# The last two output-projection tiles in plain float32, with the last three gate tiles interleaved

### Which function is being tuned?

```python
def _layer(x, c, w_ada, b_ada, w_in, w_pool_grp, pool_scale, sinks, w_pool_up, w_attn_up, w_out, ln_g, ln_b):
    mod = jax.nn.silu(c) @ w_ada + b_ada
    shift, scale, gate = jnp.split(mod, 3, axis=-1)
    u = x * (1 + scale[:, None, :]) + shift[:, None, :]
    h = u @ w_in
    ...
    merged = g_pool * (y_pool @ w_pool_up) + g_attn * (y_attn @ w_attn_up)
    out = merged @ w_out
    return _layernorm(DEEPNORM_ALPHA * x + gate[:, None, :] * out, ln_g, ln_b)
```

### What does the change do?

`("out", 3, 2)` joins `WHOLE`: its copy on ScalarE, its subtraction on VectorE and its twelve fp32r products are replaced by four plain float32 matmul calls, and `m_raw` is made twice as wide, by one more copy on ScalarE, to hold the activations for it. The end of the stream was w(3,0), w(3,1), w(3,2), w(3,3), gate tile 45, 46, 47; it becomes w(3,0), w(3,1), gate 45, w(3,2), gate 46, w(3,3), gate 47. On VectorE column 45 now comes ahead of block 2, columns 46 and 47 behind it.

```diff
-WHOLE = ("out", 3, 3)
+WHOLE = (("out", 3, 2), ("out", 3, 3))
...
-STREAM += [("mod", _n) for _n in range(2 * NK + len(GATE_AFTER), 3 * NK)]
+for _n in range(2):
+    STREAM.insert(len(STREAM) - 2 + _n, ("mod", 3 * NK - 3 + _n))
+STREAM.append(("mod", 3 * NK - 1))
...
-        m_raw = arena[:, 8192:8704]
+        m_raw = arena[:, 8192:9216]
...
-                if WEIGHTS[m] == WHOLE:
+                if WEIGHTS[m] in WHOLE:
                     return
...
-                if n == 3:
-                    nc.scalar.mul(m_raw, ps[:, 4 + n % 2], 0.5).then_inc(m_raw_made, 1)
+                if n >= 2:
+                    nc.scalar.mul(m_raw[:, (n - 2) * NB:(n - 1) * NB], ps[:, 4 + n % 2], 0.5).then_inc(m_raw_made, 1)
...
+            mod_column(3 * NK - 3)
             gated(2)
             residual(2)
             statistics(2)
-            for n in range(2 * NK + len(GATE_AFTER), 3 * NK - 1):
-                mod_column(n)
+            mod_column(3 * NK - 2)
             last_mod_column()
...
-                if WEIGHTS[m] == WHOLE:
+                if WEIGHTS[m] in WHOLE:
                     wait_landed(pe, ("w", m))
-                    pe.wait_ge(m_raw_made, 1)
+                    pe.wait_ge(m_raw_made, quarter - 1)
                     for kk in range(KT):
-                        ins = nc.tensor.matmul(ps[:, bank], m_raw[:, kk * P:(kk + 1) * P],
-                                               raw[:, slot(("w", m)), blocks[kk]], start=False, stop=kk == KT - 1)
+                        at = (quarter - 2) * KT + kk
+                        ins = nc.tensor.matmul(ps[:, bank], m_raw[:, at * P:(at + 1) * P],
+                                               raw[:, slot(("w", m)), blocks[kk]], start=False,
+                                               stop=last and kk == KT - 1)
                     ins.then_inc(w_used, 1)
                     continue
```

### What did one profiled run look like?

How to read it: one execution, slowest core, us unless ns; L and a number is a source line. 1 busy time by engine, 2 the same in 40 slices (tenths; PEclk the granted TensorE clock), 3 DMA queues, 4 the chain that set the end, 5 groups by cost and what they waited for, 6 DMA issues and landing times.

```text
span 500.7 us, 4205 instructions; the slowest of 8 cores (494.6 to 500.7 us)
## 1 busy us (share of the span) xinstructions
PE 407.6 (81%) x1640; PEld 263.4 (53%) x1640; DVE 335.9 (67%) x322; ACT 189.9 (38%) x192; POOL 0.2 (0%) x4
## 2 busy tenths in 40 slices
PE   4888875696769559885989899997799989999960
PEld 4733322232223224664767678865577666776630
DVE  0446256444626651795888898878767988887997
ACT  2500000000000003652676654545776565765610
POOL 0000000000000000000000000000000000000000
PEclk9978988888979788999799999999999989999995
DMA  8999999999999999999999999999999999999922
GB/s 218 302 321 340 342 337 336 332 340 330 332 349 333 339 336 338 337 334 334 334 341 330 349 328 338 342 323 340 339 334 344 333 339 336 339 330 342 335 89 84
DMA packets 23347, 160.21 MB, mean 320 GB/s; under 512 B 2848, under 2 KB 2976, under 8 KB 4384
## 3 DMA queue, kind: packets, MB, share of 16 engines
q1 hardware_dynamic: 22464, 157.42, 93.0%
q10 hardware_dynamic: 864, 2.53, 2.0%
HBM read 158.89 MB, written 1.05 MB: 319 GB/s over the span
## 4 chain that ended last, share of the span: by engine, by line
DMA 55%; PE 17%; DVE 16%; ACT 7%; issue 4%; ACTq 1%; SPq 0%; DVEq 0%
DMA raw<-w_in 30%; DMA raw<-w_mod 9%; DMA raw<-w_out 8%; DMA raw<-w_up 8%; DVE lo L496 6%; PE ps L769 5%; ACT hi L336 4%; DVE raw L473 4%; PE ps L781 3%; PE ps L723 3%; PE ps L718 1%; PE ps L719 1%; DVE arena L546 1%; ACT arena L394 1%; PE ps L731 1%
## 5 line engine op out<-in xcount | busy, mean ns | idle before, releaser
L496 DVE TENSOR_TENSOR lo<-raw,hi 128x2048 fp32r<-128x2048 f32 x75 | 171.4, 2289 | 57.4 <-ACT hi L336 56.6
L336 ACT CAST hi<-raw 128x2048 fp32r<-128x2048 f32 x75 | 143.0, 1908 | 108.4 <-DMA raw<-w_in 71.0
L473 DVE CUSTOM_DVE_ANT_0 raw<-raw,c,columns_sb 128x2048 f32<-128x2048 f32 x47 | 110.3, 2347 | 90.7 <-DMA raw<-w_mod 84.3
L769 PE MATMUL ps<-raw,x_in 128*128 128x512 f32 x128 | 81.2, 792 | 44.0 <-DMA raw<-w_in 33.9
L718 PE MATMUL ps<-hi,u_own 128*128 128x512 f32 x236 | 96.4, 408 | 13.9 <-ACT hi L336 13.7
L719 PE MATMUL ps<-hi,u_own 128*128 128x512 f32 x236 | 93.2, 395 | 0.0
L769 PEld LDWEIGHTS ps<-raw,x_in 128*128 128x128 f32 x128 | 30.9, 253 | 87.9 <-DMA raw<-w_in 51.6
L723 PE MATMUL ps<-lo,u_own 128*128 128x512 f32 x236 | 67.3, 407 | 6.7 <-DVE lo L496 6.5
L718 PEld LDWEIGHTS ps<-hi,u_own 128*128 128x128 f32 x236 | 44.8, 190 | 29.1 <-ACT hi L336 12.7
L723 PEld LDWEIGHTS ps<-lo,u_own 128*128 128x128 f32 x236 | 42.4, 190 | 25.9 <-DVE lo L496 18.3
L357 ACT CAST u_own<-x_in 128x128 fp32r<-128x128 f32 x16 | 4.8, 297 | 132.6 <-DVE x_in L513 132.6
(11 more groups left out here) (98 smaller groups left out, 237.6 us busy)
## 6 DMA issues: line engine op xcount, KB each, us to landing
raw<-w_in SPq DMA_DIRECT2D x68, 1024.0 KB, 19.0
raw<-w_mod SPq DMA_DIRECT2D x47, 1024.0 KB, 20.4
raw<-w_up SPq DMA_DIRECT2D x16, 1024.0 KB, 19.6
raw<-w_out SPq DMA_DIRECT2D x16, 1024.0 KB, 19.8
x_in<-xt ACTq DMA_DIRECT2D x4, 512.0 KB, 10.6
arena<-w_grp SPq DMA_DIRECT2D x1, 1024.0 KB, 18.0
raw<-w_mod SPq DMA_DIRECT2D x2, 512.0 KB, 16.1
out<-z SPq DMA_DIRECT2D x4, 256.0 KB, 2.8
```

The lines of the kernel that those rows point to most:

```text
L336: nc.scalar.copy(hi[:, m % HI], raw[:, slot(("w", m))]).then_inc(w_hi, 1)
L473: nc.vector.tensor_tensor_reduce(out=tile, in0=tile, in1=c2[:], scale=0.5, scalar=bias[:, n:n + 1], op0=ALU.mult, op1=ALU.add, accum_out=m ...
L496: nc.vector.tensor_tensor(lo[:, s], raw[:, s], hi[:, m % HI].bitcast(F32), ALU.subtract).then_inc(w_lo, 1)
L769: nc.tensor.matmul(ps[:, bank], u_full[:, k, T:], raw[:, s, n * NB:(n + 1) * NB], start=k == 0, stop=k == NK - 1)
```

### What were the times without the change?

| what | value |
|---|---|
| median of three runs | 503.0 us |
| the profiled execution | 502.51 us |
| its longest span (core 3), shortest (core 2) | 500.7 us, 494.6 us |
| busy share of the span: PE, DVE, ACT | 81%, 67%, 38% |
| DMA over the span | 160.21 MB, mean 320 GB/s |
| chain that ended last: DMA, PE, DVE, ACT | 55%, 17%, 16%, 7% |

### What was expected?

Slots and memory traffic bound the kernel to about 475 us, then VectorE on slowest core 3; its 3.2 us shrinks to 2.4 us there, 0.7 us on core 1. Taking 1.6 us: 503.0 - 1.6 = 501.4 us, range 499.7 to 503.4.

### Faster or slower?

The edit hardly moved the run time (-0.26%).

The changed kernel takes 501.65 us, median of 16 runs (499.97 to 503.48), against 503.0 us before (16 runs beside them). The ratio is 0.9974, with a 95% interval of 0.9961 to 0.9986: faster by 1.35 us, within 0.5%. The profiled execution took 501.21 us; its spans run from 494.4 to 499.3 us, and the slowest core is now core 2.

The account below looks back on a forecast made before the run.

Parts of the forecast that it names:

- Nothing happens ahead of the last tiles.: Up to about 475 us slots and memory traffic set the pace; no byte of that moves, so no change expected there.
- VectorE's bound falls by 3.2 us.: Core 3's end: removing the 2.29 us split and filling the 0.87 us wait puts block 3 at 485.2 us.
- The late landing of w(3,3), its product and its copy keep part of it.: Stream's end: w(3,3) lands about 481.7 us, block 3 about 486.0; 2.4 us gained on core 3, 0.7 on core 1.
- TensorE loses nothing by w(3,2), whose plain product costs about as much as the twelve.: TensorE, tile w(3,2): the plain product costs about as much as the twelve it replaces, so no loss.
- The way to the other side: w(3,3) lands at 484 us, block 3 at 488.2, no gain; 2 us later or scatter, about 504.5; slower by over 0.5%: 0.10.

### Why was the prediction right?

In what follows w(3,2) and w(3,3) are the last two weight tiles, gate tiles 45, 46 and 47 the last three tiles of `w_mod` (47 comes in two halves), block 3 is the last quarter of the output's columns, and the **tail** is the time from the issue of the last gate tile to the start of block 3 on VectorE, mean of the eight cores of one profile.

**The outcome.** Forecast were 501.4 us and no change beyond 0.5%; 501.65 us were measured, 1.35 us less than before (ratio 0.9974, 0.9961 to 0.9986). On another chip the changed kernel took 501.97 us against 502.88 us (ratio 0.9978, 0.9958 to 0.9997).

**The main cause of the measured outcome.** The change takes 2.29 us of splitting and a wait of 0.17 to 1.34 us ahead of it (0.87 us on the slowest core) off VectorE, but the end of the kernel hangs on landings of the last tiles, so only about 1 us arrives: the tail fell from 20.83 to 19.96 us. With one tile's transfer left out and all instructions kept, the time from the start of the last split to block 3 fell from 13.89 to 12.00 us and the kernel by a further 2.5 us; with 1.22 us of extra VectorE work put into the wait for the last tile, VectorE still waited on all eight cores.

**"Nothing happens ahead of the last tiles."** Right as far as the traces tell: the same bytes, and the last tile was issued at 464.09 us (mean of eight cores) before and at 464.34 us after.

**"VectorE's bound falls by 3.2 us."** As a bound it stands, but it was never reached. In both profiles of the changed kernel VectorE is idle for 1.04 to 1.92 us ahead of the last column on every core and again for 0.45 to 0.48 us ahead of block 3.

**"The late landing of w(3,3), its product and its copy keep part of it."** This was the right mechanism: on every core of both profiles block 3 started on ScalarE's copy of that product. Product and copy were sized well: 3.6 and 0.6 us foreseen, 3.7 and 0.6 us measured. The landing was sized in two ways, and neither was sound. From core 3 of the kernel before it was worked out by spreading four landings evenly up to the moment when the traffic dried up, which put it 13.8 us behind the issue of the last gate tile; w(3,3) was taken up 15.1 to 16.2 us behind it, 15.6 us in the mean, and 15.1 us in the mean of the second profile. **That term was mis-sized** by 1.3 to 1.8 us in the mean: it promised 2.4 us for core 3, where the mean tail of all cores shortened by 0.9 us. From core 1, where VectorE had been seen waiting for gate tile 45, it came out at 15.4 us. But that is the moment at which VectorE was done with tile 45 and took up tile 46 without a wait, so tile 46, in the place that w(3,3) now has, may have landed earlier. On cores 2 and 4 VectorE did wait for tile 46, so there the landing is seen, 16.7 and 16.4 us behind the issue; the row of core 2, where the issue was at 460.42 us:

```profile
477.07 2.35 DVE L473 CUSTOM_DVE_ANT_0 raw<-raw,c,columns_sb 128x2048 f32<-128x2048 f32 x1 [0.64 <-DMA raw<-w_mod]
```

With product and copy behind it that gives block 3 at 20.8 and 20.6 us, against 21.6 and 21.3 us on these two cores: a gain of 0.7 us, the figure that the prediction had for core 1. The forecast of 1.6 us is the middle between this 0.7 us and the mis-sized 2.4 us. That the measured 1.35 us lie so near is luck in part: the tail gave 0.9 us, and the scatter of the profiles does not say where the rest was gained.

**"TensorE loses nothing by w(3,2), whose plain product costs about as much as the twelve."** In effect right, in the price not. The plain product takes 3.67 us at the full clock; on core 1 of the kernel before the twelve products took TensorE 2.75 us, from 474.08 to 476.83 us. The 0.9 us more cost nothing here because TensorE has to wait for w(3,3) anyway.

**What was not foreseen.** First, a second path of nearly the same length: the last gate tile is taken up 16.8 us behind its issue, and its two half columns end 0.5 us ahead of the copy. With half of the last product left out, 1.7 us less for TensorE gained only 0.54 us. Second, how the parts of the change work by themselves. With the plain product alone the kernel stood at 0.9989 of before (0.9973 to 1.0005) and the tail at 20.23 us: VectorE waited 2.1 to 3.4 us for gate tile 45 instead of splitting, and three columns still stood behind that landing. With the new order alone it stood at 1.0003 (0.9989 to 1.0018): no gain is shown, and the interval lies just above the first one of the changed kernel (0.9961 to 0.9986), though it overlaps the second. There w(3,2) had still to be copied and split, TensorE waited 2.5 to 4.0 us for the copy, and on six of eight cores its granted clock fell to 0.50; on the two where it did not, the tail was 19.9 us, as with the whole change. That the whole change is worth more than the plain product alone is not shown: the intervals overlap, and the tails (20.23 against 19.96 and 19.50 us) differ by no more than twice the scatter of two profiles of one kernel.

**The way to the other side**, w(3,3) landing with the stream's very end, did not come in. A milder danger that the prediction did not name is real: TensorE now stands still for 1.2 to 2.4 us ahead of w(3,3), and if its granted clock falls to 0.50 behind that, the product takes 5.37 us and the whole gain is gone on that core. It fell on none of the sixteen cores in the two profiles of the changed kernel, on five of eight in the kernel with the extra VectorE work, within 1.3 us after TensorE had started again, and on six of eight with the new order alone. The extra VectorE work is thus not needed for it. Why it falls on one core and not on another stays open: standstills of 2.41 us (changed kernel) and 2.76 us (new order alone) were followed by the full clock, one of 1.94 us (extra work) was not.

### What carries over to other kernels?

Before removed work is credited to an engine, look at when the data of its next instruction land; where a core waits for that very tile, its row dates the landing. A tile that is taken up without a wait gives only a latest time for it, and even spacing of the landings up to the end of the traffic gave one that was 1.3 to 1.8 us too early. At the end of a transfer-bound kernel the order of the stream and the cost of each tile behind its landing count together: give the last places to tiles whose remaining work is short and runs on different engines. Where an engine waits for data, time freed on it turns into waiting, unless work whose data are there already is moved into it. A wait that a new order opens on TensorE can be followed by half the clock: with the order alone it was so on six of eight cores, and no gain was left.

### What did the runs show of the hardware?

- The mean DMA share says little about the last landings: it was 0.17 from 480 to 482 us and 0.06 from 482 to 484 us on the slowest core of the changed kernel, while the last two tiles were taken up at 482.56 and 483.75 us.
- TensorE's granted clock fell from 1.00 to 0.50 (2.4 to 1.2 GHz) around standstills of 1.94 to 3.97 us, on some cores and not on others under the same program. It fell within the standstill on two cores (new order alone) and on nine only after TensorE had started again, 0.1 to 1.3 us later. Eight plain float32 passes of 128x512 took 5.37 us in place of 3.67 us when it fell early in them.
- For one weight tile on TensorE at the full clock, the twelve fp32r products took 2.75 us and the plain float32 product 3.6 to 3.7 us.
- The time from block 3 to the end of the span varies though VectorE has the same work there: 12.3 to 14.1 us over the cores of the kernel before (mean 12.9), 12.3 to 13.5 us in the first profile of the changed kernel and 13.5 to 14.4 us (mean 13.9) in the second, in an execution whose cores all ended within 1.6 us of each other. That their stores then meet in memory was not tested.
